# Samples ahead of the prompt through the tail of a decoder layer, their expert rows gathered under the prompt's cross attention

## The diff under test

The groups become S (the 32 samples alone) and P (both prompt tiles together). Sample blocks take the 32 token columns as the stationary operand, a quarter of the contraction in each 32-row stripe of TensorE; the quarters are summed by a small product (ssum). The samples' attention and output projection are woven into the prompt's attention, their query and cross attention stand around the prompt's w_out, and their expert queries among the prompt's ca_wq blocks. The samples' two rounds become rounds 0 and 1; their 32 gathers, products (dot), weights (weigh) and sums (sum, four places at a time) are woven into the prompt's cross attention, its ca_wo and its first peer_wq blocks. All rounds share a ring of 7 places. The tail has 40 blocks where it had 35. Keys and values of the paged cache come in one gather for each page. The helpers of the sample path (s_*) are the code of before in smaller steps.

```diff
 
 BLOCKS = (
     blocks("w_in", "F", "all", range(6))
     + [("w_in", 1536, 260, "T", "all"), ("w_in", 1796, 256, "F", "all"), ("w_in", 2052, 256, "T", "all"),
        ("w_in", 2308, 256, "F", "all"), ("w_in", 2564, 256, "F", "all"), ("w_in", 2820, 256, "T", "all")]
     + blocks("ca_wk", "F", "mem", range(4)) + blocks("ca_wv", "T", "mem", range(4))
-    + blocks("w_out", "T", "A", range(4)) + blocks("w_out", "T", "B", range(4))
-    + blocks("ca_wq", "F", "A", range(4)) + blocks("ca_wq", "F", "B", range(4))
-    + blocks("ca_wo", "T", "A", range(4)) + blocks("ca_wo", "T", "B", range(2))
-    + blocks("peer_wq", "F", "A", range(1)) + blocks("ca_wo", "T", "B", range(2, 4))
-    + blocks("peer_wq", "F", "A", range(1, 3)) + blocks("peer_wq", "F", "all", range(3, 8))
-    + blocks("peer_wq", "F", "B", range(3))
+    + blocks("w_out", "T", "S", range(4)) + blocks("ca_wq", "T", "S", range(4))
+    + blocks("w_out", "T", "P", range(4)) + blocks("ca_wo", "T", "S", range(4))
+    + [b for i in range(4) for b in blocks("ca_wq", "F", "P", (i,)) + blocks("peer_wq", "T", "S", (2 * i, 2 * i + 1))]
+    + blocks("ca_wo", "T", "P", range(4)) + blocks("peer_wq", "F", "P", range(8))
 )
-OUT_A, OUT_B, Q_A, Q_B, O_A, O_B, O_C, H_B = 20, 24, 28, 32, 36, 40, 43, 52
-HEAD_A = (42, 45, 46, 47, 48, 49, 50, 51)
+OUT_S, Q_S, OUT_P, O_S, Q_P, O_P, H_P = 20, 24, 28, 32, 36, 48, 52
+HEAD_S = (37, 38, 40, 41, 43, 44, 46, 47)
+SUMMED = tuple(range(Q_S, Q_S + 4)) + HEAD_S
 RING = 3
...
 
 def ring_places():
 
-    place, before, held, landings = [], [], {}, []
-    for n in range(SLOTS):
-        r = (n - WIDE) % (NEAR + FAR)
-        s = n % NEAR if n < WIDE else NEAR + r if r < FAR else r - FAR
-        place.append(s)
-        before.append(held.get(s))
-        landings.append(16 * (1 + sum(x == s for x in place[:-1])))
-        held[s] = n
+    place = [n % NEAR for n in range(SLOTS)]
+    before = [n - NEAR if n >= NEAR else None for n in range(SLOTS)]
+    landings = [16 * (1 + n // NEAR) for n in range(SLOTS)]
     return place, before, landings
...
-        + [("rounds", it) for it in range(NIT)] + [("finish", 2)])
-    X1, XN, gr, hX, QX, MK, MV, MR, SCx, PTx, SSx, PTy, softx = (
-        M[k] for k in ("X1", "XN", "gr", "hX", "QX", "MK", "MV", "MR", "SCx", "PTx", "SSx", "PTy", "softx"))
-    keys, SA, dg = (M[k] for k in ("keys", "SA", "dg"))
+         ("rw_last", 0), ("rw_sample", None), ("rw_out", 1), ("rw_last", 1), ("fill", 11),
+         ("sgu_gate", None), ("attn", 0), ("attn", 1), ("sgu_norm", None), ("attn", 2), ("s_qb", None), ("attn", 3),
+         ("sgu", 2), ("attn", 4), ("sgu", 0), ("attn", 5), ("sgu", 1), ("attn", 6),
+         ("s_sc", 1), ("attn", 7), ("s_sc", 0), ("s_mx", 1), ("attn", 8), ("s_mx", 0), ("s_nm", 1), ("s_pt", 1),
+         ("attn", 9), ("s_nm", 0), ("s_pt", 0), ("s_o", 1), ("attn", 10), ("s_o", 0), ("s_ot", 1), ("attn", 11),
+         ("s_ot", 0), ("attn", 12), ("s_gsum", None), ("fill", 19), ("attn", 13), ("s_gscale", None)]
+        + [("lin", OUT_S + i) for i in range(4)]
+        + [("attn", 14), ("part", 0), ("attn", 15), ("stat", (0, 2)), ("attn", 16), ("norm", (0, 2)), ("attn", 17),
+           ("lin", Q_S), ("attn", 18), ("ssum", Q_S), ("lin", Q_S + 1), ("gsum", 0), ("ssum", Q_S + 1), ("lin", Q_S + 2),
+           ("gsum", 1), ("gscale", 0), ("ssum", Q_S + 2), ("lin", Q_S + 3), ("gsum", 2), ("gscale", 1),
+           ("ssum", Q_S + 3), ("s_qx", None), ("gsum", 3), ("gscale", 2), ("gscale", 3), ("s_ck", 0), ("s_ck", 1)]
+        + [("lin", OUT_P), ("s_cmx", None), ("s_cnm", None), ("lin", OUT_P + 1), ("s_cpt", None), ("lin", OUT_P + 2),
+           ("s_cv", 0), ("lin", OUT_P + 3), ("s_cv", 1), ("stat", (0, 1)), ("s_oxt", 0), ("s_oxt", 1), ("stat", (0, 0)),
+           ("s_oxt", 2), ("s_oxt", 3), ("norm", (0, 1))]
+        + [("lin", O_S + i) for i in range(4)] + [("norm", (0, 0)), ("part", 1), ("lin", Q_P), ("stat", (1, 2)), ("norm", (1, 2))]
+        + [("lin", 37), ("lin", 38), ("ssum", 37), ("lin", 39), ("ssum", 38), ("lin", 40), ("lin", 41), ("ssum", 40),
+           ("lin", 42), ("ssum", 41), ("lin", 43), ("lin", 44), ("ssum", 43), ("lin", 45), ("ssum", 44), ("lin", 46),
+           ("lin", 47), ("ssum", 46), ("ssum", 47), ("s_score", None)]
+        + [("cross", 0), ("topk", (0, 4)), ("cross", 1), ("topk", (0, 4)), ("cross", 2), ("topk", (0, 4)), ("cross", 3),
+           ("topk", (0, 3)), ("gate", 0), ("shares", 0), ("cross", 4), ("topk", (1, 5)), ("cross", 5), ("topk", (1, 5)),
+           ("cross", 6), ("topk", (1, 5)), ("gate", 1), ("shares", 1), ("cross", 7), ("dot", 0), ("cross", 8), ("dot", 1),
+           ("cross", 9), ("dot", 2), ("cross", 10), ("dot", 3), ("weigh", 0)]
+        + [("lin", O_P), ("dot", 4), ("sum", 0), ("dot", 5), ("dot", 6), ("lin", O_P + 1), ("dot", 7), ("weigh", 1), ("sum", 1),
+           ("dot", 8), ("dot", 9), ("lin", O_P + 2), ("dot", 10), ("dot", 11), ("weigh", 2), ("sum", 2), ("dot", 12),
+           ("lin", O_P + 3), ("stat", (1, 1)), ("dot", 13), ("stat", (1, 0)), ("dot", 14), ("norm", (1, 1)), ("dot", 15),
+           ("weigh", 3), ("sum", 3), ("norm", (1, 0)), ("dot", 16), ("lin", H_P), ("dot", 17), ("score", 0), ("topk", (2, 3)),
+           ("dot", 18), ("topk", (2, 3)), ("dot", 19), ("weigh", 4), ("sum", 4), ("topk", (2, 3)), ("dot", 20),
+           ("topk", (2, 3)), ("dot", 21), ("topk", (2, 3)), ("gate", 2), ("lin", H_P + 1), ("dot", 22), ("shares", 2),
+           ("score", 1), ("dot", 23), ("weigh", 5), ("sum", 5), ("topk", (3, 3)), ("dot", 24), ("topk", (3, 3)),
+           ("dot", 25), ("lin", H_P + 2), ("topk", (3, 3)), ("dot", 26), ("score", 2), ("topk", (3, 3)), ("dot", 27),
+           ("weigh", 6), ("sum", 6), ("topk", (3, 3)), ("dot", 28), ("dot", 29), ("residual", 1), ("dot", 30), ("dot", 31),
+           ("weigh", 7), ("sum", 7)]
+        + [("rounds", it) for it in range(SAMPLE_ITS, NIT)] + [("finish", 0)])
...
-        for t, (t0, m) in enumerate(TILES):
-            sp.dma_start(X1[0:m, t, :], io["x_all"][t0:t0 + m, :]).then_inc(S.sem("X1_in"), 16)
+        sp.dma_start(io["o_cv"], VL[0:TS, 2, :]).then_inc(S.sem("out_cv"), 16)
+        load_block(20)
+        sp.wait_ge(*at("dve_sg", ("y", 1)))
+        sp.wait_ge(S.sem("out_cv"), 16)
+        sp.dma_start(X1s[:], io["x_all"][T:N, :]).then_inc(S.sem("X1s_in"), 16)
+        load_block(21)
+        sp.wait_ge(*at("dve_sa", ("sc", 0)))
+        for r in range(2):
+            sp.dma_start(M["gS"][:, r, :], io["gains"][r:r + 1, :].to_broadcast([TS, D])).then_inc(S.sem("gS_in"), 16)
+        load_block(22)
+
+        sp.wait_ge(*at("pe_sa", ("o", 0)))
+        for i, b in enumerate((0, 2, 4, 6, 1, 3, 5, 7)):
+            sp.dma_start(MR[:, b, :], io["mk_s"][b]).then_inc(S.sem(f"mr{b}_in"), 16)
+            if i % 2:
+                load_block(23 + i // 2)
+        load_block(27)
+
+        sp.wait_ge(*at("pe_at", ("o", NA - 1)))
+        sp.wait_ge(S.sem("out_h"), 16 * 5)
+        for t, (t0, m) in enumerate(TILES[0:2]):
+            sp.dma_start(X1[:, t, :], io["x_all"][t0:t0 + m, :]).then_inc(S.sem("X1_in"), 16)
         for r in range(3):
             sp.dma_start(gr[:, r, :], io["gains"][r:r + 1, :].to_broadcast([P, D])).then_inc(S.sem("gr_in"), 16)
-        sp.dma_start(MK[:], io["o_memk"]).then_inc(S.sem("mk_in"), 16)
-        sp.dma_start(MV[:], io["o_memv"].rearrange("(k p) n -> p k n", p=P)).then_inc(S.sem("mv_in"), 16)
-        for b in range(23, 28):
+        for b in range(28, 31):
             load_block(b)
-            if b > 25:
-                k = 2 * (b - 26)
-                sp.dma_start(MR[:, k, :], io["mk_s"][k]).then_inc(S.sem(f"mr{k}_in"), 16)
-        for i, b in enumerate((None, 4, 6, 1, 3, 5, 7, None)):
-            load_block(Q_A + i)
-            if b is not None:
-                sp.dma_start(MR[:, b, :], io["mk_s"][b]).then_inc(S.sem(f"mr{b}_in"), 16)
         for b in (0, 2, 1, 3, 4, 6, 5, 7):
             sp.wait_ge(*at("pe_mr", ("k", b % 2)))
             sp.dma_start(MR[:, b, :], io["mv_s"][b]).then_inc(S.sem(f"mr{b}_in"), 16)
-        for b in range(O_A, O_A + 3):
-            load_block(b)
+        sp.wait_ge(*at("dve_gn", (3, "P")))
+        for j in range(2):
+            sp.wait_ge(S.sem(f"out_stage{j}"), 16 * 8)
+        load_block(31)
+        load_block(32)
+        sp.dma_start(MK[:], io["o_memk"]).then_inc(S.sem("mk_in"), 16)
+        load_block(33)
+        sp.wait_ge(*at("pe_mr", ("v", 1)))
+        sp.dma_start(MV[:], io["o_memv"].rearrange("(k p) n -> p k n", p=P)).then_inc(S.sem("mv_in"), 16)
+        load_block(34)
         sp.wait_ge(*at("dve_cx", "ys"))
         sp.dma_start(keys[:], io["keysT"]).then_inc(S.sem("keys_in"), 16)
-        for b in range(O_A + 3, O_C + 2):
+        for b in range(35, 39):
             load_block(b)
         sp.wait_ge(*at("dve_nx", (1, 2)))
         for g in range(4):
-            sp.dma_start(gr[32 * g:32 * g + 32, 0, :], XN[0:TS, 2, :]).then_inc(S.sem("xs_in"), 16)
-        for b in range(O_C + 2, len(BLOCKS)):
```

(165 more changed lines are left out.)

1111 lines of the change are left out of this document (537 added, 574 removed).

## The computation

```python
h = rmsnorm(x) @ w_in                                  # four mixers: RWKV-7, FoX, SGU, dilated attention
x += concat_g(rmsnorm_g(mixer_g(h_g))) @ w_out
x += softmax(q @ mk.T / 16) @ mv @ ca_wo               # q = rmsnorm(x) @ ca_wq; 4 heads, 256 memory rows
                                                       # samples have their own mk, mv: 16 MB in all
xt = rmsnorm(x)
q = (xt @ peer_wq).reshape(n, 8, 2, 128)
s = einsum('phcd,hcnd->phcn', q, keys)                 # 128 keys per half
top_s, top_i = top_k(s, 16)                            # 16 x 16 candidate sums, the best 16 of them
best_s, e_idx = ...
act = gelu(einsum('pd,phkd->phk', xt, u_tab[e_idx]))
x += einsum('phk,phkd->pd', softmax(best_s) * act, v_tab[e_idx])
y = rmsnorm(x)
```

## Where the time went without the edit

| what | value |
|---|---|
| median of 3 runs | 1213.23 us (1210.83 to 1216.11) |
| span of the profiled execution | 1208.7 us |
| PE / DVE / ACT / POOL busy | 87% / 55% / 37% / 32% |
| moved by DMA | 403.75 MB, mean 334 GB/s |
| chain that ended last, by engine | PE 56%, DMA 29%, ACT 9% |

### Profiler output for the unedited kernel

One profiled execution on the slowest core, in us unless ns is written; L12 is line 12 of the kernel. 1 busy time (PEld: TensorE's weight loads), 2 busy tenths in 40 slices (PEclk: granted clock), 3 DMA queues, 4 the chain that ended last, 5 costly groups with the idle time before them and its releaser, 6 DMA issues.

```text
span 1208.7 us, 13408 instructions
## 1 busy us (share of the span) xinstructions
PE 1056.9 (87%) x4644; PEld 594.7 (49%) x4644; DVE 667.0 (55%) x1704; ACT 447.5 (37%) x1269; POOL 388.7 (32%) x382
## 2 busy tenths in 40 slices
PE   6999999899999997999999898887778778877776
PEld 5778876665697675544454454322223222222111
DVE  2362236456411338666576667676767666666454
ACT  3232220334122223444443445345434443444343
POOL 0510004550000002534453355463444344444330
PEclk9999999999999998999999999999999999999989
DMA  8421232743996779999999999999999999999994
GB/s 329 141 105 36 70 108 77 295 150 120 358 397 261 320 235 362 426 428 426 427 426 426 426 427 426 427 427 426 427 426 427 426 427 427 426 427 426 426 427 185
DMA packets 62069, 403.75 MB, mean 334 GB/s; under 512 B 8561, under 2 KB 11569, under 8 KB 15409
## 3 DMA queue, kind: packets, MB, share of 16 engines
q0 software_dynamic: 43520, 306.24, 60.4%
q1 hardware_dynamic: 16176, 94.56, 20.6%
q10 hardware_dynamic: 2304, 2.10, 0.5%
HBM read 396.92 MB, written 5.42 MB: 333 GB/s over the span
## 4 chain that ended last, share of the span: by engine, by line
PE 56%; DMA 29%; ACT 9%; DVE 3%; issue 1%; POOL 1%; SPq 0%; ACTq 0%; POOLq 0%; DVEq 0%
PE ps L1236 21%; DMA near<-peer_uv,idx 14%; PE ps L691 14%; DMA far<-peer_uv,idx 11%; PE ps L699 7%; DMA W<-ca_wv 2%; ACT dg L1580 2%; PE ps L820 2%; ACT L1560 1%; PE ps L1219 1%; ACT L1571 1%; DVE near L2161 1%; DMA W<-w_out 1%; ACT wv L1575 1%; DMA W<-ca_wq 1%
## 5 line engine op out<-in xcount | busy, mean ns | idle before, releaser
L1236 PE MATMUL ps<-near,dg 128*128 128x512 f32 (+1 forms) x896 | 439.1, 617 | 79.7 <-ACT dg L1580 79.6
L2251 POOL DMA_INDIRECT near<-peer_uv,idx x224 | 251.1, 1121 | 409.7 <-PE ps L1236 300.3
L2161 DVE CUSTOM_DVE_ANT_0 near<-near,XN 128x1024 f32<-128x1024 f32 x206 | 252.0, 1223 | 136.8 <-DMA near<-peer_uv,idx 136.4
L1236 PEld LDWEIGHTS ps<-near,dg 128*128 128x128 f32 (+1 forms) x896 | 157.0, 187 | 294.8 <-ACT dg L1580 158.5
L691 PE MATMUL ps<-xT,W 128*128 128x288 f32 (+2 forms) x896 | 188.5, 349 | 4.7 <-DMA W<-ca_wq 1.7
L691 PEld LDWEIGHTS ps<-xT,W 128*128 128x128 f32 x896 | 145.9, 192 | 76.6 <-issue 57.7
L1571 ACT ACTIVATE gl<-act 128x1 f32<-128x1 f32 x288 | 58.0, 202 | 322.5 <-DVE act L2161 322.2
L1236 PE MATMUL ps<-far,dg 128*128 128x512 f32 (+1 forms) x256 | 125.4, 623 | 31.0 <-ACT dg L1580 31.0
L1580 ACT ACTIVATE dg<-const,wv 128x128 f32<-128x128 f32 (+1 forms) x288 | 113.1, 393 | 9.4
L1236 PEld LDWEIGHTS ps<-far,dg 128*128 128x128 f32 (+1 forms) x256 | 41.1, 176 | 114.3 <-ACT dg L1580 72.7
L2251 POOL DMA_INDIRECT far<-peer_uv,idx x64 | 67.5, 1054 | 83.3 <-PE ps L1236 76.3
(11 more groups left out here) (404 smaller groups left out, 1107.9 us busy)
## 6 DMA issues: line engine op xcount, KB each, us to landing
W<-w_in SPq DMA_DIRECT2D x11, 1024.0 KB, 4.8
W<-peer_wq SPq DMA_DIRECT2D x11, 1024.0 KB, 8.8
W<-w_out SPq DMA_DIRECT2D x8, 1024.0 KB, 7.1
MR<-mk_s SPq DMA_DIRECT2D x8, 1024.0 KB, 9.6
W<-ca_wq SPq DMA_DIRECT2D x8, 1024.0 KB, 8.0
MR<-mv_s SPq DMA_DIRECT2D x8, 1024.0 KB, 10.6
W<-ca_wo SPq DMA_DIRECT2D x8, 1024.0 KB, 7.3
W<-ca_wk SPq DMA_DIRECT2D x4, 1024.0 KB, 5.0
```

The lines of the kernel that those rows point to most:

```text
L1236: ins = mm(PS[0:m, 2 + 2 * t + half, :], dg[:, n % DGS, 0:m], row(n)[:, D + half * 512:D + (half + 1) * 512], start=False, stop=False, ski ...
L2161: V.tensor_tensor_reduce(out=u, in0=u, in1=x, scale=1.0, scalar=0.0, op0=ALU.mult, op1=ALU.add, accum_out=M["act"][:, par, k:k + 1]).then_ ...
L2251: G.indirect_dma_start(row(n), None, io["peer_uv"], bass.IndirectOffsetOnAxis(ap=M["idx3"][:, it % 3, k:k + 1], axis=0))\
```

## Forecast, written ahead of the run

The prediction took transfers at 2.46 us each as the bound once gathers start: 402 us plus 730 us for 297 transfers, 20 us of holes and 7 us of tail, span 1159, timed about 1165 us; range 1138 to 1195 us.

## Timing with the edit

Slower: a run takes 8.4% more time than it did.

The changed kernel takes 1315.59 us (median of 4 runs, 1311.42 to 1319.76) against 1212.67 us on the same chip: 1.0836 times the time of before, with a 95% interval of 1.0802 to 1.0869. It is 103 us slower. The profiled execution has a span of 1312.0 us.

The account below looks back on a forecast made before the run.

Parts of the forecast that it names:

- The stream of gathers is held by transfers, at 2.46 us each.: From about 460 us transfers hold the kernel before: 288 gather steps of 2.46 us take 707 us, weight blocks some 25 more.
- The stream can start at 402 us, since some 50 us of the prompt's work leave the way.: Ahead of the gathers: prompt's cross part, output projection and first head blocks leave, about 50 us of TensorE; start near 402 us.
- The samples' own blocks take back part of it, at 2.46 us of transfer each.: Ahead of the gathers: some 20 sample blocks, 2.46 us of transfer each, take back part of the earlier start.
- A prompt block is two passes of eight products at 3.65 us.: In the prompt's first head blocks: two passes of eight products each were said to cost 3.65 us.
- 20 us of holes, and the rows hide.: In the gather stream: 20 us of holes, from seven places, four sample rows freed at a time, VectorE's products and prompt selection.
- The other side: Samples' chain delays the prompt, sample gathers run in fits; prompt stream starts near 570 us: 570 + 629 + 20, about 1220; slower 0.06.

## Review

### Why the prediction was wrong

The prediction was 1165 us, 48 us faster than before; the kernel takes 1315.59 us, 103 us slower. The main cause: the samples go ahead of the prompt on the same engines, in one fixed order, so their chain (the samples' steps from w_out to the selection of experts) and their rows (their 32 gathers, with products and sums) delay the stream of prompt gathers by more than they save at its end. The first prompt gather leaves at 643.2 us in place of 460.3 us, 183 us later, and the stretch from there to the end is only 80 us shorter for the 32 sample gathers that no longer close it. With the samples' rows left out of both kernels the changed one takes 1252.61 us and the one before 1135.49 us: 117 us of delay in the stretch ahead. With the samples' tail left out as well the changed kernel takes 1152.16 us: 100 us of the 117 go with the samples' chain, and the new attention stage stays in as a loss of its own.

Point by point:

- *The stream of gathers is held by transfers, at 2.46 us each.* This was right. Without the 32 sample gathers the kernel before takes 76.7 us less, 2.40 us for each. With the samples' gathers left out of both kernels, the stretch from the first prompt gather to the end is 669.3 us in the kernel before and 670.0 us in the changed one.
- *The stream can start at 402 us, since some 50 us of the prompt's work leave the way.* This step failed, and not by the work that leaves the way. The first sample gather stands 13.8 us behind the start of the prompt's cross attention; cross attention started at 388.3 us in the kernel before, so with the stages ahead unchanged the gather would have left at 402 us. But those stages did not stay: cross attention starts at 488.0 us, 99.7 us later, and the first sample gather left at 501.8 us. What matters more, the first prompt gather left at 643.2 us in place of 460.3 us. By stages, in the traces: with the new attention stage the prompt's w_out starts 44 us later (344.4 against 300.5 us, with no samples' tail in the kernel at all); the samples' tail added 102 us (581.9 against 479.8 us for the first prompt gather, with and without it); their rows added 61 us (643.2 against 581.9 us); and 24 us came back, since from w_out to the first gather the prompt alone takes 135.4 us where prompt and samples together took 159.8 us. 44 + 102 + 61 - 24 = 183 us.
- *The attention stage stays as it is.* The prediction took this for granted and gave it no term. With the samples' tail and rows left out, the stage takes 120.2 us where it took 79.6 us, and TensorE's waits for the tables that VectorE makes for each unit grow from 2.9 to 23.7 us. VectorE does its work in the order of the list. The change sets the third mixer's gate ahead of attention, where it stood behind, and VectorE waits 10.8 us for the last of the gate's tables, which are asked for behind 4 MB of sample keys and values; TensorE then waits 13.9 and 6.3 us for VectorE. With the gate three units later the kernel took 1308.7 us, 7 us less with intervals that just overlap, and TensorE waited 9.0 and 9.4 us in other units. The Trainium skill says in "Trainium Architecture — The Big Picture", section "Inside one NeuronCore", that each engine has its own instruction stream and that they meet only through semaphores; the traces agree: one late table holds up VectorE for 10.8 us and TensorE, which waits for the table that VectorE makes next, for 13.9 us.
- *The samples' own blocks take back part of it, at 2.46 us of transfer each.* The term was mis-sized and its mechanism was the lesser one. With those transfers cut to 1/128 of their bytes the kernel took 1300.52 us, 15 us less. The chain costs 100 us, as leaving it out shows (1152.16 against 1252.61 us): some 57 us of products of its own (some 29 us in the kernel before, where the samples rode along with the prompt in ca_wq and peer_wq), 31 us more of idle TensorE, and the rest slower products of the prompt at a lower clock. It is a line of small steps (a 1 to 2 us product, a copy, a sum of quarters, a norm), each waiting for another engine, and the prompt's blocks stand in the same line. The prompt's ca_wq took 28.4 us without it and 59.5 us with it. In the prompt's cross attention, which took 19.8 us without the chain and 37.1 us with it, the samples' selection of experts stands in VectorE's line (25.6 us busy in place of 10.2 us) and TensorE waits for the prompt's softmax.
- *A prompt block is two passes of eight products at 3.65 us.* The piece of 3.65 us is the eight products of one tile alone (16 instructions, two for each product); a block for both tiles takes 7.15 us, which is what stands between two sums. The sentence can be read as 3.65 us for each pass or for both; if it was meant for both, it was half of what a block takes. The start does not hang on it.
- *20 us of holes, and the rows hide.* This step failed too. Between 501.8 and 653.3 us 35 gathers were issued, one in 4.3 us in place of 2.46 us. Four rows are given back at a time, a product waits on VectorE behind the addition of a whole block, and TensorE waits 35.0 us ahead of the sums. The rows cost 63 us in the changed kernel (1315.59 against 1252.61 us) and 76.7 us in the one before (1212.22 against 1135.49 us): about 14 us were hidden, uncertain by some 8 us.
- *The other side.* The prediction named this mechanism, a delayed prompt and gathers in fits, gave any slowing a chance of 0.06, and priced it at 1220 us by a prompt stream that starts near 570 us. It was 643 us. With that start its own sum, at 2.49 us for each (1.05 MB at 421 GB/s), is 643 + 256 x 2.49 + 5 blocks x 2.49 + 7 us = 1300 us, near the span of 1312.0 us.
- *TensorE's clock* was in no term. From attention to the first prompt gather it was 0.98 to 1.00 stage by stage in the kernel before and 0.74 to 0.94 in the changed one, that is, for part of the time TensorE ran at 1.2 in place of 2.4 GHz. With 101.6 us of added products ahead of its waits the clock rose to 0.94 to 1.00 and TensorE's other instructions took some 40 us less, but the kernel took 1308.09 us, a ratio whose interval overlaps that of the changed kernel. So the low clock goes with the waits, and what it costs by itself was not settled; the prompt's products that slowed with the samples' tail in the kernel come to some 16 us (6.4 us in ca_wq and peer_wq, 7.6 us in cross attention, 1.7 us in transposes). The Trainium skill says in "TensorE: Matmul & The Clock Gate", section "Part 1: The HAM clock gate", that the slow state is the default and activity releases it; the trace agrees, the granted clock went from 0.74 to 1.00 in cross attention when products filled its waits.

What stays open: how much of the 44 us in attention is the gate with its late tables, how much the interleaving itself. The traces show 21 us more of waiting for VectorE's tables, but no run puts the gate back behind attention or its loads ahead of the 4 MB, and none separates the woven attention as a whole. What the low clock costs by itself is open too. And whether the rows would hide if places were given back one at a time was not tried.

### What to carry to other kernels

When one stream of transfers sets the end, ask only when its last long part can start. Work that is moved ahead of that start must fit into idle time of the engines in their fixed order, not just into idle time of the DMA queues: here the queues had room and 32 rows still cost 63 us where they had cost 77. Look as well at what else changes places: a stage set ahead of its old place needs its small loads sooner, and here VectorE waited 10.8 us for a table of 128 KB. Here the samples' part of two weight matrices was cheap as 32 more columns of the prompt's products; set in front as a chain of its own it paid for products of its own and for the waits between its steps, and it held up what stood behind it.

### What was not expected of the hardware

- The DMA engines show a share of 1.01 in both kernels, but the stream runs at 426 to 428 GB/s in the kernel before and at 419 to 423 GB/s in most slices of the changed one, over 261 transfers of 1.05 MB some 9 us by the rates. The changed kernel with the rows left out has 421 GB/s too, and the kernel before with its last two rounds left out still has 427 GB/s, by the rates of its page:

```profile
GB/s 342 125 111 35 75 52 172 53 377 58 162 359 401 261 312 254 325 427 426 428 426 426 428 425 427 427 426 428 426 426 427 426 427 427 426 428 426 427 427 175
```

  The changed kernel has a ring of 7 places in place of 8 and later 13, other addresses and another order of users. Which of them makes the 1.4% was not tried. It did not lengthen the end: without the rows both kernels take 669 to 670 us from the first prompt gather on. The kernel before loads 10 weight blocks from 454 us on, shortly ahead of that gather, and the changed one 5 from 570 us on, and five blocks at 2.46 us are an estimated 12 us.
- 101.6 us of extra products on TensorE, placed ahead of its waits, cost nothing that could be measured, and the clock rose with them.
